# Attention steps of a three-block network: the order of casts, turned weights, exponents, divisions and turns

## What was changed

It moves calls on three engines; no operation is added or taken away.

- Casts of the next chunk (`split_high_next`) stand ahead of `spread_act` and `exp_act` in a step, and `spread_act` ahead of `exp_act`.
- `out_dve` stands right behind `mask_dve`, ahead of `split_low_next` and `half_dve`.
- In the even layer ScalarE copies chunk 10 out and casts the turned activations before the exponents of head 0; the last query job is turned ahead of the activations; `split_low` of chunk 12 stands ahead of the first mask.
- In the odd layer the jobs of the heads are turned within the first tile of a chunk, after four of its eight column steps, and `evac_act` stands ahead of the odd step's exponents.
- In all three, the half (3, 1) is made after the turn of the second output half, and `turn_dve` stands ahead of the `half_dve` for it. In the even layer half (3, 0) moves behind step 9, so that no half stands between steps 7, 8 and 9; in the last attention none stands between steps 8 and 9.

The diff, cut to its core:

```diff
-def chunk_pe(T, k, m, tiles, after=None):
+def chunk_pe(T, k, m, tiles, after=None, within=None):
...
         for kt in range(KT):
+            if t == 0 and kt == 4 and within is not None:
+                within()
...
     chunk_pe(T, k, 10, TWO, after10)
+    T.e.wait_ge(*T.next(k.s["evac"], 2))
+    jobs.pe(T, k, range(2, 3))
     T.e.wait_ge(*T.next(k.s["gla_done"]))
     turn_pe(T, k, k.mix_tile, TWO, 4, at=1)
-    T.e.wait_ge(*T.next(k.s["evac"], 2))
-    jobs.pe(T, k, range(2, 3))
     step_pe(T, k, a, 1)
...
-    for n in range(7):
+    for n in range(6):
         half_pe(T, k, n // 2, n % 2)
-        if n < 6:
-            step_pe(T, k, a, 2 + n)
+        step_pe(T, k, a, 2 + n)
     step_pe(T, k, a, 8)
     step_pe(T, k, a, 9)
-    half_pe(T, k, 3, 1)
+    half_pe(T, k, 3, 0)
     attended(T, k)
     turn_pe(T, k, lambda t, rows: k.mix[:, t, 512:1024], TWO, 4, at=5)
+    half_pe(T, k, 3, 1)
...
+    evac_act(A, k, g.pr, 10, r=r)
+    jobs_act(A, k, g.swa_jobs, SWA_BANKS, range(2, 3))
+    turn_act(A, k, TWO, 4, k.xT[0], at=1)
     exp_act(A, k, a, 0)
-    evac_act(A, k, g.pr, 10, r=r)
-    turn_act(A, k, TWO, 4, k.xT[0], at=1)
-    jobs_act(A, k, g.swa_jobs, SWA_BANKS, range(2, 3))
-    exp_act(A, k, a, 1)
-    spread_act(A, k, a, 1)
-    for n in range(2, 10):
-        exp_act(A, k, a, n)
-        spread_act(A, k, a, n)
+    for n in range(1, 10):
         if 2 <= n < 6:
             split_high_next(A, k, 13 + (n - 2) // 2, (n % 2,))
+        spread_act(A, k, a, n)
+        exp_act(A, k, a, n)
...
         mask_dve(V, k, a, n)
+        out_dve(V, k, a, n)
+        if 2 <= n < 6:
+            split_low_next(V, k, 13 + (n - 2) // 2, (n % 2,))
         if n in (4, 6, 8):
             half_dve(V, k, n // 2 - 2)
-        if 2 <= n < 6:
-            split_low_next(V, k, 13 + (n - 2) // 2, (n % 2,))
-        out_dve(V, k, a, n)
+    turn_dve(V, k, TWO, 4, tuple(part[:, 4:8, :] for part in k.xT), at=5)
     half_dve(V, k, 3)
-    turn_dve(V, k, TWO, 4, tuple(part[:, 4:8, :] for part in k.xT), at=5)
...
+    def turn_heads(m):
+        T.e.wait_ge(k.s["evac"], k_evac + m - 5)
+        jobs.pe(T, k, range(m - 6, m - 5))
+
     def after(m, t):
         if t == 0:
-            T.e.wait_ge(k.s["evac"], k_evac + m - 5)
-            jobs.pe(T, k, range(m - 6, m - 5))
...
     for m in (7, 8, 9):
-        chunk_pe(T, k, m, TWO, lambda t, m=m: after(m, t))
+        chunk_pe(T, k, m, TWO, lambda t, m=m: after(m, t), lambda m=m: turn_heads(m))
...
         split_high_next(A, k, c0 + m + 2, (1,))
+        evac_act(A, k, o.pr, m, r=r)
+        spread_act(A, k, a, 2 * (m - 7) + 1)
         exp_act(A, k, a, 2 * (m - 7) + 1)
-        spread_act(A, k, a, 2 * (m - 7) + 1)
-        evac_act(A, k, o.pr, m, r=r)
...
             mask_dve(V, k, a, s)
-            split_low_next(V, k, c0 + m + 2, (part,))
             V.e.wait_ge(k.s["evac"], evac + 4)
             out_dve(V, k, a, s)
+            split_low_next(V, k, c0 + m + 2, (part,))
...
     for s in (6, 7, 8, 9):
         mask_dve(V, k, a, s)
-        if s >= 8:
-            half_dve(V, k, s - 8)
+        out_dve(V, k, a, s)
         if s in (6, 7):
             split_low_next(V, k, c0 + 12, (s - 6,))
-        out_dve(V, k, a, s)
-    split_low_next(V, k, c0 + 13)
+        if s == 8:
+            half_dve(V, k, 0)
+            split_low_next(V, k, c0 + 13)
+            half_dve(V, k, 1)
...
     for n in range(4):
         for part in range(2):
-            half_pe(T, k, n, part)
+            if (n, part) != (3, 1):
+                half_pe(T, k, n, part)
             step_pe(T, k, dsa, 2 + 2 * n + part)
     attended(T, k)
     turn_pe(T, k, lambda t, rows: k.mix[:, t, 512:1024], TWO, 4, at=3)
+    half_pe(T, k, 3, 1)
...
+            spread_act(A, k, dsa, 2 + 2 * n + part)
             exp_act(A, k, dsa, 2 + 2 * n + part)
-            spread_act(A, k, dsa, 2 + 2 * n + part)
...
             mask_dve(V, k, dsa, 2 + 2 * n + part)
+            out_dve(V, k, dsa, 2 + 2 * n + part)
+            if n % 2 == 1:
+                split_low_next(V, k, c0 + 14 + n // 2, (part,))
             if part == 0 and n >= 1:
                 half_dve(V, k, n - 1)
-            if n % 2 == 1:
-                split_low_next(V, k, c0 + 14 + n // 2, (part,))
-            out_dve(V, k, dsa, 2 + 2 * n + part)
```

More of the change, by code:

```diff
@@ L1678, in even_dve @@
     V.e.wait_ge(*V.next(s["bias_loaded"], 32))
+    split_low_next(V, k, 12)
     mask_dve(V, k, a, 0)
-    split_low_next(V, k, 12)
+    jobs_dve(V, k, g.swa_jobs, SWA_BANKS, range(2, 3))
     turn_dve(V, k, TWO, 4, k.xT, at=1)
-    jobs_dve(V, k, g.swa_jobs, SWA_BANKS, range(2, 3))
     V.e.wait_ge(s["evac"], evac + 8)
@@ L1790, in odd_act @@
         jobs_act(A, k, o.jobs, (2,), range(m - 6, m - 5))
+        spread_act(A, k, a, 2 * (m - 7))
         exp_act(A, k, a, 2 * (m - 7))
-        spread_act(A, k, a, 2 * (m - 7))
         split_high_next(A, k, c0 + m + 2, (1,))
+        evac_act(A, k, o.pr, m, r=r)
+        spread_act(A, k, a, 2 * (m - 7) + 1)
         exp_act(A, k, a, 2 * (m - 7) + 1)
-        spread_act(A, k, a, 2 * (m - 7) + 1)
-        evac_act(A, k, o.pr, m, r=r)
     jobs_act(A, k, o.jobs, (2,), range(4, 5))
     turn_act(A, k, TWO, 4, k.xT[0])
+    split_high_next(A, k, c0 + 12, (0,))
+    spread_act(A, k, a, 6)
     exp_act(A, k, a, 6)
-    spread_act(A, k, a, 6)
-    split_high_next(A, k, c0 + 12, (0,))
+    split_high_next(A, k, c0 + 12, (1,))
+    spread_act(A, k, a, 7)
     exp_act(A, k, a, 7)
-    spread_act(A, k, a, 7)
-    split_high_next(A, k, c0 + 12, (1,))
     spread_act(A, k, a, 8)
@@ L1837, in odd_dve @@
         mask_dve(V, k, a, s)
-        if s >= 8:
-            half_dve(V, k, s - 8)
+        out_dve(V, k, a, s)
         if s in (6, 7):
             split_low_next(V, k, c0 + 12, (s - 6,))
-        out_dve(V, k, a, s)
-    split_low_next(V, k, c0 + 13)
+        if s == 8:
+            half_dve(V, k, 0)
+            split_low_next(V, k, c0 + 13)
+            half_dve(V, k, 1)
     half_dve(V, k, 2)
+    turn_dve(V, k, TWO, 4, tuple(part[:, 4:8, :] for part in k.xT), at=3)
     half_dve(V, k, 3)
-    turn_dve(V, k, TWO, 4, tuple(part[:, 4:8, :] for part in k.xT), at=3)
     split_low_next(V, k, c0 + 14)
```

## The computation

```python
logits = einsum(q, k) * scale + bias        # masked to -inf outside the window / the chosen keys
probs = softmax(logits)                     # swa: with a sink logit in the denominator
o = einsum(probs, v)                        # swa and odd: times silu(gate)
h = h + concat(o over heads) @ w_out
```

## Baseline

| | us |
|---|---|
| median of 3 runs | 1950.97 (1950.46 to 1954.15) |
| the profiled execution | 1949.45 |
| its span, from the first to the last instruction | 1947.3 |
| busy: TensorE / its weight loads / VectorE / ScalarE / GpSimd | 1860.2 / 1609.0 / 1402.5 / 1201.1 / 67.9 |

### Profiler output for the unedited kernel

One profiled execution on the slowest core, in us unless ns is written; L12 is line 12 of the kernel. 1 busy time (PEld: TensorE's weight loads), 2 busy tenths in 40 slices (PEclk: granted clock), 3 DMA queues, 4 the chain that ended last, 5 costly groups with the idle time before them and its releaser, 6 DMA issues.

```text
span 1947.3 us, 31979 instructions
## 1 busy us (share of the span) xinstructions
PE 1860.2 (96%) x11015; PEld 1609.0 (83%) x11015; DVE 1402.5 (72%) x2030; ACT 1201.1 (62%) x1889; POOL 67.9 (3%) x106
## 2 busy tenths in 40 slices
PE   8989889899998989999999999999999889999997
PEld 7959879799998968788888888888887888779996
DVE  5555565765556667998999898989898666556555
ACT  6536455454446656787878787878777655454443
POOL 2000000000000010000000000000000023100000
PEclk9979999999999989999999999999999999999999
DMA  8515324355554638999999999999998341135552
GB/s 304 174 66 194 109 90 161 126 180 185 189 180 150 203 119 328 361 383 365 365 366 375 359 374 363 359 365 357 367 359 323 119 152 66 44 98 193 180 187 88
DMA packets 129568, 454.01 MB, mean 233 GB/s; under 512 B 15182, under 2 KB 20206, under 8 KB 129216
## 3 DMA queue, kind: packets, MB, share of 16 engines
q1 hardware_dynamic: 119920, 435.74, 63.1%
q10 hardware_dynamic: 8544, 13.30, 2.1%
q0 software_dynamic: 1008, 3.67, 0.5%
HBM read 450.53 MB, written 5.27 MB: 234 GB/s over the span
## 4 chain that ended last, share of the span: by engine, by line
PE 89%; DVE 6%; ACT 3%; issue 1%; DMA 0%; ACTq 0%; DVEq 0%
PE ps L275 27%; PE ps L276 26%; PE ps L277 26%; PE ps L1057 2%; PE ps L1040 1%; DVE low L260 1%; PE ps L2697 1%; DVE xT_low L341 1%; PE ps L961 1%; PE ps L1068 1%; PE ps L409 1%; ACT high L251 1%; PE ps L2763 1%; ACT xT_high L329 0%; ACT logit L1086 0%
## 5 line engine op out<-in xcount | busy, mean ns | idle before, releaser
L260 DVE TENSOR_TENSOR low<-ring,high 128x1024 fp32r<-128x1024 f32 x828 | 979.3, 1222 | 230.1 <-ACT high L251 228.2
L251 ACT CAST high<-ring 128x1024 fp32r<-128x1024 f32 x828 | 833.7, 1050 | 199.8 <-PE ps L277 170.5
L275 PE MATMUL ps<-high,xT_high 128*128 128x256 f32 (+2 forms) x1848 | 644.1, 349 | 31.3 <-DVE xT_low L341 16.2
L276 PE MATMUL ps<-low,xT_high 128*128 128x256 f32 (+2 forms) x1848 | 626.2, 339 | 0.0
L277 PE MATMUL ps<-high,xT_low 128*128 128x256 f32 (+2 forms) x1848 | 622.8, 337 | 0.0
L275 PEld LDWEIGHTS ps<-high,xT_high 128*128 128x128 f32 (+1 forms) x1848 | 349.5, 189 | 73.7 <-DVE xT_low L341 14.3
L277 PEld LDWEIGHTS ps<-high,xT_low 128*128 128x128 f32 (+1 forms) x1848 | 349.5, 189 | 41.6
L276 PEld LDWEIGHTS ps<-low,xT_high 128*128 128x128 f32 (+1 forms) x1848 | 350.7, 190 | 34.1
L275 PE MATMUL ps<-high,smallT_high 128*128 128x512 f32 (+2 forms) x582 | 226.0, 388 | 5.0 <-DVE smallT_low L856 4.8
L276 PE MATMUL ps<-low,smallT_high 128*128 128x512 f32 (+2 forms) x582 | 226.0, 388 | 0.0
L277 PE MATMUL ps<-high,smallT_low 128*128 128x512 f32 (+2 forms) x582 | 225.0, 387 | 0.0
(11 more groups left out here) (355 smaller groups left out, 1436.5 us busy)
## 6 DMA issues: line engine op xcount, KB each, us to landing
ring<-in_stream SPq DMA_DIRECT2D x828, 512.0 KB, 5.1
bias_rows<-bias_line ACTq DMA_DIRECT2D x2, 1536.0 KB, 13.1
wide<-in_wide_rows ACTq DMA_DIRECT2D x5, 512.0 KB, 5.5
work<-bias_rows ACTq DMA_DIRECT2D x2, 1024.0 KB, 9.0
h<-in_x SPq DMA_DIRECT2D x2, 512.0 KB, 4.8
work<-bias_rows ACTq DMA_DIRECT2D x2, 512.0 KB, 6.3
token_rows<-mix ACTq DMA_DIRECT2D x1, 1024.0 KB, 4.6
consts<-in_consts ACTq DMA_DIRECT2D x1, 870.0 KB
```

The lines of the kernel that those rows point to most:

```text
L251: A.e.copy(k.high[:, slot, cols], k.ring[:, slot, cols]).then_inc(flow.high_made, 1)
L260: V.e.tensor_tensor(k.low[:, slot, cols], k.ring[:, slot, cols], k.high[:, slot, cols].bitcast(F32), ALU.subtract).then_inc(flow.split, 1)
L275: T.e.matmul(out, x[0], w[0], start=start, stop=False, **more)
L276: T.e.matmul(out, x[0], w[1], start=False, stop=False, **more)
```

## A guess before measuring

TensorE, 96% busy, was taken as bound by waits and the lower clock that follows them, except in the last attention's steps. 13.3 + 2.3 + 6.1 + 1.4 = 23.1 us off the median 1950.97 gave 1928, range 1917 to 1942.

## Timing with the edit

Change in run time: -1.5%.

The changed kernel takes 1922.55 us (median of 4 runs, 1921.16 to 1924.25) against 1951.72 of the kernel before on the same chip: ratio 0.9849, 95% interval [0.9836, 0.9861], 29.2 us less. The forecast was 1928, range 1917 to 1942. The profiled execution took 1924.25, its span is 1921.9. It is the longest of the four, and the profiled one of before (1949.45) is shorter than all four of before's runs, so the two traces differ by 25.4 us of span and not by 29.2.

What follows compares the result with a forecast made beforehand.

Steps and rivals of the forecast that it cites:

- Sliding-window attention, 13.3 forecast: Even layer, 95.1 to 148.6: 30.3 us of work plus 5.3 of waits for 53.5, 10 low us left; bounds 17.9 and 5.1.
- The 0.6 at the weighed sum of step 5: Sliding-window attention: TensorE waits 0.6 us behind step 4's cast, which now stands ahead of spread_act(4).
- the 0.25 at the turn behind it: Sliding-window attention: TensorE waits 0.25 us at the turn after step 5's weighed sum, from the same early cast.
- the term of 10: Sliding-window attention: 10 low-clock us taken for the 27.8 of before, costing 10 x 0.46 = 4.6 us.
- VectorE becomes nearly the bound: Sliding-window attention: VectorE's steps of 3.8 us, 4.4 with a half, against TensorE's 3.4 to 3.6; over 80% busy.
- Odd layer, 8.4 forecast (2.3 and 6.1): Chunks 7 to 9 gain 2.3 us (bounds 0 and 2.66); the part at 232.5 to 261.7 gains 6.1 (7.7 and 4.5).
- 3.4 low us around the turn stay: Odd layer, 232.5 to 261.7: 3.4 us at the lower clock remain, taking 1.6 off the 7.7 us gain.
- Last attention, 1.4 forecast: Its end: 0.6 us from waits and 0.8 from the clock, steps unchanged; bounds -0.9 and 3.8.
- a quarter of its cost was counted: End of the last attention: of the 3.2 us that 6.9 low us cost, a quarter, 0.8, is gained.
- the rival in which they break: Last attention's dense steps: later exponents open idle time, the clock falls, 30 us more, about 1958; chance 0.06.
- That the clock stays as low as it is: Rival, all stages: waits shorten but fall as often, TensorE drops after each; about 1940 us; chance 0.15.
- That turns keep it low: Rival: the start, odd layer's turn and three ends run low, some 10 us more, 4.6 us: 1933; chance 0.08.

## Looking back

### Why the prediction was right, step by step

**Sliding-window attention, 13.3 forecast: 15.7 by the trace, 16.5 by the kernel that has it alone.** The stage was to take 30.3 of work, 5.3 of waits and 4.6 for a low clock, 40.2; it took 37.7. The waits sum to 4.7 (2.4 + 1.9 + 0.4), with the places that were named: 1.06 at the turn of head 0 (1.1 forecast), and 0.57, 1.14 and 0.57 in steps 8 and 9 (0.5, 1.3 and 0.5). The 0.6 at the weighed sum of step 5 is 0.72, the 0.25 at the turn behind it 0.19. TensorE's timeline of the changed kernel:

```profile
100.04 0.55 PE L1068 MATMUL ps<-consts,logit 128*128 128x128 f32 x3 [1.06 <-ACT small L1088]
...
123.06 0.91 PE L1057 MATMUL ps<-proj,probT 128*128 128x64 f32 x6 [0.57 <-ACT probT L1100]
125.11 0.90 PE L1068 MATMUL ps<-consts,logit 128*128 128x128 f32 x3 [1.14 <-ACT small L1088]
126.58 1.54 PE L1057 MATMUL ps<-proj,probT 128*128 128x64 f32 x6 [0.57 <-ACT probT L1100]
```

The terms of the waits as listed in the prediction add up to 4.9 and not to the 5.3 that it sums with. The clock gave (1 - 0.91) / 0.5 x 37.7 = 6.8 low us, where 10 were taken: 1.5 us of gain more. It fell only behind the three waits of steps 8 and 9: the last row is 1.54 us long, against 0.88 for the same six products at full clock. But this size is one execution's. In the second profile of the changed kernel the clock also fell behind the waits of step 5, and the same stage was 38.75 us long at 0.87, which is 10 low us:

```profile
95.20:133.95 38.75, 34.87 (x172) 25.69 (x172) 29.55 (x91) 20.15 (x63) 0.00 (x0) 0.87 0.25 82
```

So the term of 10 was well chosen, and the 6.8 of the first trace were luck.

That VectorE becomes nearly the bound was right in length and did not cost anything yet. Its timeline in the changed kernel, the first instruction of three masks:

```profile
103.13 0.56 DVE L1115 SCALAR_TENSOR_TENSOR logit<-ps,work 128x384 f32<-128x384 f32 x1 [1.21 <-PE ps L1040]
...
106.84 0.55 DVE L1115 SCALAR_TENSOR_TENSOR logit<-ps,work 128x384 f32<-128x384 f32 x1
...
110.55 0.55 DVE L1115 SCALAR_TENSOR_TENSOR logit<-ps,work 128x384 f32<-128x384 f32 x1
```

A step takes VectorE 3.71 us (3.8 forecast), without an idle moment; TensorE's scores follow each other in 3.39 (102.18, 105.56, 108.96). So VectorE falls 0.32 us behind in each of these steps, which the distance of a whole step between mask and turn absorbs; no wait behind VectorE stands there. VectorE was busy for 29.38 of 37.70 us, 78%; over 80% was named as a sign, and did not come.

**Odd layer, 8.4 forecast (2.3 and 6.1): 12.6 by the trace, of which 1.6 are not the change's; 13.1 by the kernel that has it alone.** Windows of the kernel before, cut at the places of the rows of after above:

```profile
199.00:230.80 31.80, 29.14 (x236) 27.97 (x235) 17.08 (x33) 15.59 (x39) 0.00 (x0) 1.00 0.32 101
230.80:261.70 30.90, 24.11 (x124) 20.39 (x122) 19.77 (x43) 12.98 (x32) 0.00 (x0) 0.89 0.27 89
261.70:275.20 13.50, 13.49 (x56) 10.91 (x57) 8.22 (x11) 5.39 (x12) 0.00 (x0) 0.87 0.49 157
```

The first part won 3.5 (31.8 to 28.3), and its bound was 2.66. All four waits went, 2.66 of idle time as worked out, but 0.84 of busy time went with them at a clock of 1.00 in both kernels, some 0.2 for each wait. The profile ends a product where it models its end; a wait's row starts there, while without the wait the next product would have begun earlier. The bound left that out. The kernel with turns behind the tile shows the same the other way round: three rows of 2.27 us made the stage 2.9 longer, again 0.2 for each.

The second part won 7.4 (30.9 to 23.5; 6.1 forecast, bounds 4.5 and 7.7). The idle time left was forecast as 1.0 + 0.95 + 0.35 = 2.3 and is 2.66: 0.92 at the turn of the first heads' output (forecast at a weighed sum), 0.64 before scores of head 6, 0.73 at `attended`, 0.36 at the turned parts. What failed is "3.4 low us around the turn stay": none stayed. The third part, 1.6 us (13.5 to 11.9), was in no step: a low stretch of before that lies behind the attention, at 262.6 to 266, is gone. That the wait of 2.1 us ahead of it became 0.36 does not explain it: the kernel with the last attention changed alone has the odd layer as before, with the same wait of 2.1 us, and took 11.90 us there at a clock of 1.00. Its rows for this part and for the stretch behind it:

```profile
261.70:273.60 11.90, 11.90 (x56) 9.74 (x56) 8.19 (x11) 5.34 (x11) 0.00 (x0) 1.00 0.54 180
273.60:303.95 30.35, 26.90 (x212) 26.43 (x211) 17.67 (x34) 17.48 (x33) 0.00 (x0) 0.94 0.38 138
```

So the odd layer's own gain is the 3.5 and the 7.4, 10.9 us.

**Last attention, 1.4 forecast: 0.9 by the trace, 1.9 by the medians of the kernel that has it alone, which is not told from none.** By the prediction's own figures the gain at full clock is 1.8 - 0.5 - 0.9 = 0.4, not 0.6. The wait of L1057 for L1102 came, 0.82 for 0.9, and the last wait for L341, 1.8 before, is gone. In its place the turn itself ran at the lower clock:

```profile
1699.69 0.43 PE L1057 MATMUL ps<-proj,probM 16*128 16x64 f32 x2 [0.82 <-ACT probM L1102]
...
1702.27 1.97 PE L308 MATMUL ps<-consts,mix 128*128 128x128 f32 x8 [0.38 <-DVE mix L1144]
```

Eight turns take 1.97 us here, against 1.09 of the same eight in the kernel before. The 12 us around the end of before have the same mean clock as those of after in the section on the result:

```profile
1729.10:1741.10 12.00, 10.23 (x35) 7.98 (x34) 5.38 (x9) 4.34 (x8) 0.00 (x0) 0.72 0.41 132
```

So none of the low time went, where a quarter of its cost was counted; the low stretch only starts earlier. The 0.9 is the wait. Even that is not sure: by the table loads ahead of and behind this attention, the trace of the kernel that has it alone and the second one of the changed kernel show no gain there (0.1 us lost in each). Steps in between kept their length, so the rival in which they break did not come.

**Given back, 3.0: in no step of the prediction, and not the change's doing.** Windows of the stretch behind the odd layer, of before and then of after; the work and the waits are the same:

```profile
275.20:304.00 28.80, 25.34 (x212) 24.87 (x211) 17.68 (x34) 17.48 (x33) 0.00 (x0) 1.00 0.43 145
```
```profile
247.40:277.70 30.30, 26.85 (x212) 26.38 (x211) 17.68 (x34) 17.45 (x33) 0.00 (x0) 0.94 0.42 139
```

0.94 over 30.3 us is 3.6 low us, 1.7 by the price of 0.46 each, and 1.5 were given back. The kernel with the last attention changed alone has 30.35 at 0.94 here, with no change ahead of it. Together with the part ahead, the stretch takes 42.3 us in before (13.5 + 28.8), 42.2 in after (11.9 + 30.3) and 42.25 in that kernel: in these three traces the low clock lies in one of the two places or in the other, and nothing is won or lost. At the other place, the end of the program, the lead falls by 1.5 us in that kernel too. Why the clock falls in one execution and not in another isn't settled.

**The rivals.** That the clock stays as low as it is fell with the windows above: 27.8 low us became 6.8, and 10 in the second profile. That turns keep it low did not come either: with the job, the turn of the activations and scores gathered at 96.6 to 99 the clock was 1.00, and eight turns took 1.04 us, not 1.97:

```profile
96.60 0.66 PE L961 MATMUL ps<-consts,proj 128*128 128x128 f32 x4
97.09 1.04 PE L308 MATMUL ps<-consts,mix 128*128 128x128 f32 x8
```

The Trainium skill, TensorE: Matmul & The Clock Gate, section "Part 4: PE-mode transpose", has the upper clock not set in under transpose mode; these rows, in which it is kept through 2.4 us of turns and scores, and the earlier trace rows, in which it rose right behind such a stretch, do not bear that out. Whether it sets in under turns alone no run here shows.

So the forecast was 23.1, and the gain 25.4 by the two traces and 29.2 by the medians. The mechanism and the places of the waits were right. Against the traces the forecast was short by 2.4 us in the first stage (1.5 of them the clock, which was luck, 0.6 waits) and by 2.5 in the odd layer (1.6 of clock in its second part, 0.8 of product ends in its first). Of what stood in no step, the 1.6 us won behind the odd layer and the 3.0 given back are the clock of these two executions; the last attention came out 0.5 lower. The other 3.8 us up to 29.2 lie between the profiled executions and the medians, and no trace shows their place.

### What to carry to other kernels

In an engine's list, which it works through in order, put what can run now ahead of what still has to wait, not each step's work in one block. Before, ScalarE stood idle for 3.87 us ahead of a step's exponents, with a cast for a later chunk queued behind them, and behind that cast a subtraction and a division on VectorE that TensorE waited for. With ScalarE's order turned round alone the kernel took 13 us less by the medians, of which its trace shows 10 in this stage. When a wait is priced, look at what runs behind it too: waits of 0.9 to 2.4 us were followed by 3 to 13 us at half the clock here, each of which loses 0.46 where TensorE sets the pace; others of this length were followed by none. And before a difference of a few us between two variants is put down to their code, compare the granted clock in the stages that they share, in more than one execution.

### What the runs showed of the hardware

- The same code with the same waits took 32.70 us in one kernel's profiled execution and 37.40 in another's, at mean clocks of 0.95 and 0.82. At these clocks 3.3 and 13.5 us of the stage were low, and 10.2 x 0.46 = 4.7 is the whole difference: the price taken from two steps holds for a stage.
- The clock does not always fall behind the same wait. In two profiles of the changed kernel the weighed sum of step 5 waits for 0.72 us and the turn behind it for 0.19; in the first the clock stayed at 1.00, in the second the three turns were already slow, and 6 us around them had a mean of 0.72. The rows are those of the first and then of the second:

```profile
115.05 0.55 PE L1068 MATMUL ps<-consts,logit 128*128 128x128 f32 x3 [0.19 <-ACT small L1088]
```
```profile
114.55 0.80 PE L1068 MATMUL ps<-consts,logit 128*128 128x128 f32 x3 [0.19 <-ACT small L1088]
```

- A low microsecond costs little where TensorE waits for others anyway. In the kernel with the sliding-window attention changed alone, the odd layer's second part, with the code of before, was 30.8 us long at 0.94, against 30.9 at 0.89 in before: TensorE's idle time there was 8.3 us for 6.8, so the waits grew by what the clock gave.

```profile
215.50:246.30 30.80, 22.49 (x125) 19.02 (x124) 19.82 (x43) 12.94 (x32) 0.00 (x0) 0.94 0.26 89
```

- A wait costs more than its row: four rows of 2.66 us in total gave 3.5 when they went, and three of 2.27 cost 2.9 when they came back, all at a clock of 1.00.
